# Where VectorE makes the low part of the second weight unit ahead, in a streaming-encoder trunk

### What is the reference?

```python
mod = (cond @ w_ada[l] + b_ada[l])[:, None, :]
sh1, sc1, g1, sh2, sc2, g2 = jnp.split(mod, 6, axis=-1)
u = x * (1.0 + sc1) + sh1
y = mixer(u)                       # ends in "@ w_out" (layer 0) or "@ w_o" (layer 1)
x = layer_norm(ALPHA * x + (1.0 + g1) * y, ln_g[l, 0], ln_b[l, 0])
u = x * (1.0 + sc2) + sh2
h = u @ w_up                       # (256, 2048) @ (2048, 2 * 5504)
y = (gelu(conv(g)) * a) @ w_down   # a, g: the halves of h
x = layer_norm(ALPHA * x + (1.0 + g2) * y, ln_g[l, 1], ln_b[l, 1])
```

### What was edited?

In the stages with a gated tail (out, o, down_a, down_b), the tail runs ahead of the low part of the second unit ahead (`j == own + 1`) instead of behind it. Where a layer norm with a next stage follows (`hold`), the last chunk leaves that low part out, and the layer norm makes it behind the fourth piece of u's low part. These stages' four chunks are written out on VectorE instead of standing in a loop of two.

```diff
-            def steps(key, lo, hi, mid=None, tail=None, more=True, norm=None):
+            def steps(key, lo, hi, mid=None, tail=None, more=True, norm=None, hold=False):
                 ph = PH[key]
+                gated = key[1] in ("out", "o", "down_a", "down_b")
...
                     for j in range(2, own + 2):
+                        if gated and j == own + 1:
+                            tail(c0, i)
+                            if hold and c0 + 2 * i == hi - 1:
+                                continue
                         if j < own or more or c0 != hi - 1:
                             lo_unit(ph, c0, i, j, ph["kts"][j] * NCOL if j < own else UNIT)
...
-                    if tail:
+                    if tail and not gated:
                         tail(c0, i)
...
-                elif norm is not None:
+                elif norm is not None or gated:
                     for c in range(lo, hi):
                         body(lo + (c - lo) % 2, (c - lo) // 2)
...
-            def layer_norm(s, last):
+            def layer_norm(s, last, after=None):
...
                 for v in range(8):
                     u_lo(U_LN[s] + v, slice(2 * v, 2 * v + 2), v % 2)
+                    if v == 3:
+                        lo_unit(PH[after], 0, 0, 1, UNIT)
...
                     steps(down, 0, 4, tail=y_out(down, name == "up_a", name == "up_b"),
-                          more=not (layer == DEPTH - 1 and name == "up_b"))
+                          more=not (layer == DEPTH - 1 and name == "up_b"),
+                          hold=layer < DEPTH - 1 and name == "up_b")
...
-            steps((0, "out"), 0, 4, tail=y_out((0, "out"), True, True))
-            layer_norm(0, False)
+            steps((0, "out"), 0, 4, tail=y_out((0, "out"), True, True), hold=True)
+            layer_norm(0, False, (0, "up_a"))
             mlp(0)
-            layer_norm(1, False)
+            layer_norm(1, False, (1, "qkv"))
...
-            steps((1, "o"), 0, 4, tail=y_out((1, "o"), True, True))
-            layer_norm(2, False)
+            steps((1, "o"), 0, 4, tail=y_out((1, "o"), True, True), hold=True)
+            layer_norm(2, False, (1, "up_a"))
```

### Where does the old version spend its time?

One profiled execution on the slowest core, in us unless ns is written; L12 is line 12 of the kernel. 1 busy time (PEld: TensorE's weight loads), 2 busy tenths in 40 slices (PEclk: granted clock), 3 DMA queues, 4 the chain that ended last, 5 costly groups with the idle time before them and its releaser, 6 DMA issues.

```text
span 2524.2 us, 30811 instructions
## 1 busy us (share of the span) xinstructions
PE 2301.7 (91%) x10449; PEld 1902.9 (75%) x10449; DVE 1746.1 (69%) x1914; ACT 1018.7 (40%) x1005; POOL 0.2 (0%) x4
## 2 busy tenths in 40 slices
PE   1579956989999999999989999998999999999996
PEld 1458744868888888888867887876888888888885
DVE  5966787878776667776768667768778645555455
ACT  0243331345553344443343343533555433444432
POOL 0000000000000000000000000000000000000000
PEclk9689967989999999999989999898999999999998
DMA  7988786857876778776849887577587566555553
GB/s 277 328 298 316 237 267 209 313 204 245 285 261 235 258 246 297 262 260 238 269 172 326 307 293 239 152 261 277 193 292 248 199 195 211 185 183 183 163 192 128
DMA packets 407842, 612.43 MB, mean 243 GB/s; under 512 B 20868, under 2 KB 204860, under 8 KB 405964
## 3 DMA queue, kind: packets, MB, share of 16 engines
q1 hardware_dynamic: 407756, 611.33, 71.2%
HBM read 609.15 MB, written 2.10 MB: 242 GB/s over the span
## 4 chain that ended last, share of the span: by engine, by line
PE 86%; DVE 7%; DMA 3%; ACT 2%; issue 2%; SPq 0%; DVEq 0%; ACTq 0%
PE bank L1125 26%; PE bank L1127 26%; PE bank L1134 26%; DMA ada_w<-in_w_ada 2%; DVE ada_acc L290 2%; PE bank L1199 2%; DVE ada_acc_gla L290 1%; ACT w_hi L468 1%; DVE ada_acc_start L290 1%; PE bank L1156 1%; ACT u_f L620 1%; PE bank L1146 1%; DVE w_lo L725 1%; PE bank L1159 0%; PE bank L1400 0%
## 5 line engine op out<-in xcount | busy, mean ns | idle before, releaser
L725 DVE TENSOR_TENSOR w_lo<-w_raw,w_hi 128x2048 fp32r<-128x2048 f32 x380 | 846.3, 2234 | 531.3 <-ACT w_hi L468 464.4
L468 ACT ACTIVATE w_hi<-w_raw 128x2048 fp32r<-128x2048 f32 x380 | 710.0, 1871 | 969.7 <-PE bank L1127 915.4
L1125 PE MATMUL bank<-w_hi,u_hi 128*128 128x512 f32 (+1 forms) x2304 | 908.8, 396 | 2.1 <-DVE u_lo L1101 1.2
L1127 PE MATMUL bank<-w_hi,u_lo 128*128 128x512 f32 (+1 forms) x2304 | 896.6, 390 | 0.0
L1134 PE MATMUL bank<-w_lo,u_hi 128*128 128x512 f32 (+1 forms) x2304 | 563.5, 387 | 2.3 <-DVE w_lo L725 2.3
L1125 PEld LDWEIGHTS bank<-w_hi,u_hi 128*128 128x128 f32 x2304 | 439.4, 191 | 95.2 <-issue 5.1
L1127 PEld LDWEIGHTS bank<-w_hi,u_lo 128*128 128x128 f32 x2304 | 438.9, 190 | 90.9 <-issue 3.1
L1134 PEld LDWEIGHTS bank<-w_lo,u_hi 128*128 128x128 f32 x2304 | 429.2, 188 | 90.7 <-DVE w_lo L725 3.2
L290 DVE SCALAR_TENSOR_TENSOR ada_acc<-ada_w,silu_c,ada_acc 128x512 f32<-128x512 f32 x555 | 416.5, 751 | 21.4 <-DMA ada_w<-in_w_ada 1.5
L1125 PE MATMUL bank<-w_hi,hid_hi 128*128 128x512 f32 x688 | 270.2, 393 | 0.0
L1127 PE MATMUL bank<-w_hi,hid_lo 128*128 128x512 f32 x688 | 269.4, 392 | 0.0
(11 more groups left out here) (182 smaller groups left out, 1132.7 us busy)
## 6 DMA issues: line engine op xcount, KB each, us to landing
ada_w<-in_w_ada SPq DMA_DIRECT2D x384, 512.0 KB, 5.2
w_raw<-in_w_up SPq DMA_DIRECT2D x344, 512.0 KB, 5.5
w_raw<-in_w_down SPq DMA_DIRECT2D x152, 512.0 KB, 4.8
w_raw<-in_w_qkv SPq DMA_DIRECT2D x96, 512.0 KB, 5.5
w_raw<-in_w_in_ab SPq DMA_DIRECT2D x64, 512.0 KB, 6.3
w_raw<-in_w_out_ab SPq DMA_DIRECT2D x32, 512.0 KB, 6.9
w_raw<-in_w_o SPq DMA_DIRECT2D x32, 512.0 KB, 6.5
w_raw<-in_w_down SPq DMA_DIRECT2D x40, 256.0 KB, 3.7
```

What stands on the lines that cost most here:

```text
L468: nc.scalar.activation(whi[:, u % HL_SLOTS, 0:width], raw[:, u % RAW_SLOTS, 0:width], ACT.Copy).then_inc(w_hi, 1)
L725: nc.vector.tensor_tensor(wlo[:, u % HL_SLOTS, 0:width], raw[:, u % RAW_SLOTS, 0:width], whi[:, u % HL_SLOTS, 0:width].bitcast(f32), ALU.s ...
L1125: nc.tensor.matmul(banks[t][:, 0:width], h[:, kt, t * P:(t + 1) * P], w, start=first and n == 0, stop=False)
L1127: ins = nc.tensor.matmul(banks[t][:, 0:width], l[:, kt, t * P:(t + 1) * P], w, start=False, stop=False)
```

### How long did it take before?

| | before |
|---|---|
| median of 3 runs | 2524.87 us |
| the profiled execution's own span | 2524.2 us |
| TensorE busy | 2301.7 us (91%) |
| VectorE busy | 1746.1 us (69%) |
| ScalarE busy | 1018.7 us (40%) |
| low parts of weight units (L725) | 380 of them, 2234 ns each |
| chain that ended last, by engine | PE 86%, DVE 7%, DMA 3%, ACT 2%, issue 2% |

### Faster or slower?

New time over old: 0.996, so close to no change.

The changed kernel takes 2514.27 us (median of 5 runs, 2513.16 to 2516.67) against 2525.21 us (5 runs, 2524.83 to 2527.1) before. The ratio is 0.996 with a 95% interval of 0.9949 to 0.9971, which is 10.1 us of gain, between 7.3 and 12.9 (10.9 us between the two medians). The profiled execution took 2515.87 us and its span is 2514.0 us.

A forecast was written before the change was run, and what follows sets the result against it. TensorE sets the pace, but at three layer norms it runs out of work and the chain goes through VectorE. Three gains of 2.5 us sum to 7.5 us, other terms nothing, giving 2517.4 us, range 2513.5 to 2520.5.

The forecast's parts named there:

- The step that was mis-sized: At three layer norms: the gate product starts 2.5 us earlier, right after the last low pass; 3 x 2.5 = 7.5 us.
- all that follows moves with it: Behind the gate product at each norm: sum, statistics, norm and transposes move earlier with it, by 2.5 us.
- The moved low part fits: Behind the fourth piece of u: 2.29 us of low part fit into VectorE's 6.13 us idle, costing nothing.
- 2.6 us of slack: At 20 other chunk ends: low part ends about 6.4 us after the chunk, wanted after 9.1 us; nothing moves.
- the way to a slower kernel: At 20 other chunk ends: late low parts or reloads hold TensorE about 0.6 us each, 12 us; 2529 us; chance 0.04.
- the 15 us that the prediction gave such loads: Loads into freed raw slots start some 15 us later at the norms; slots ahead are full, so no term.

### Why the forecast held, and where it was too small

**The cause.** The gain is one low part of a weight unit (2.3 us of VectorE's work for the next stage) taken off the chain at three layer norms, where TensorE has run out of work and waits for VectorE. With that low part left out of the three last chunks, and the old order kept at the 20 other chunk ends, the kernel took 2515.1 us, as little as with the whole change (2514.3); with the low part put back between tail and norm, and all else kept, it took 2523.5 of the 2525.5 us before. In the traces the way from a sub-layer's last low pass (TensorE's last work on the old u) to its first pass on the new u shrinks by 2.67, 3.14 and 2.69 us, 8.5 in all: 7.9 by the low part and its wait, 0.6 by the chunks being written out.

**The step that was mis-sized.** The prediction let the gate product, VectorE's first step behind the last low pass, start 2.5 us sooner at each of three norms, and all else follow: 3 x 2.5 = 7.5 us and 2517.4 us. Timed were 10.1 us (7.3 to 12.9) and 2514.27 us. The path was right: the low part stood between the low pass and the gate product. Two pieces were missing from its term. It took the first norm's 2.5 us for all three, while at the second norm ScalarE's high part, for which the low part waits, ends 0.73 us after the low pass instead of 0.27, so that the gate product was held back 2.93 us longer than after the change, against 2.48 at the other two. The row with that high part (1282.05 + 1.92) stood among the prediction's rows; TensorE's end there (1283.24) did not enter its sum. And it took "all that follows moves with it" as a shift of unchanged length, while the tail got 0.2 us shorter at each norm, since its chunks are no longer in a loop: with the loops alone written out the steps of the tail follow each other after 0.03 us instead of 0.13, and the way from the gate product to the norm's first step takes 3.96 us instead of 4.16. That makes 7.9 + 0.6 = 8.5 us.

**What stays open.** The last 1.6 us up to the timed 10.1 (2.4 up to the 10.9 between the medians) are inside the interval. In the profiled pair of executions they are TensorE's clock coming back at the first unit behind the norm (1.24 us at the first norm, 0.32 at the third), but over the traces of five kernels, 15 norms, that unit takes 9.3 to 11.7 us with no tie to the gap before it. So 8.5 us are shown, and whether the change brings anything beyond them is not settled. On a cold start the Trainium skill ("TensorE: Matmul & The Clock Gate", section "HAM oscillation — how this bites in real kernels") says, of a kernel whose TensorE stood waiting for loads, that when the wait is long enough the clock falls and the next batch starts cold. The traces agree in all 15 norms as to the first work behind the wait, the transposes of u: their third group of four takes 1.08 to 1.09 us each time. The first unit behind them still ran partly cold in 13 norms (granted clock 0.78 to 0.90 over the unit); in the other two it ran at 1.00 throughout, the clock having come back before the fourth group of transposes (0.63 us there, 1.08 to 1.09 in the 13).

**What cost nothing, as forecast.** The moved low part fits where VectorE is idle while TensorE works on the first unit: 2.28 us of the 6.13 idle before, and 2.69 us are still idle behind it (the unit itself was 1.24 us shorter there, by the clock). At the 20 other chunk ends the low part was forecast to end 6.4 us after the chunk, with 2.6 us of slack; the two long stretches that hold 14 of them are as long as before (719.94 us before, 719.95 after; 712.35 both times), and so is the stretch with three more (424.88 and 424.84), so the way to a slower kernel, 0.6 us lost at each end, did not open. The loads behind the low part do start later, as SyncE's own rows show, before and after:

```profile
530.91 2.27 SPq L301 DMA_DIRECT2D w_raw<-in_w_up  x4
```

```profile
528.98 13.53 SPq L301 DMA_DIRECT2D w_raw<-in_w_up  x4
```

The four loads are issued over 13.53 us instead of 2.27, because two of them wait for the raw slot of the moved low part, which is done at 541.41 (539.13 + 2.28). The last is issued 9.3 us later than before (542.51 against 533.18), less than the 15 us that the prediction gave such loads: before the change, too, SyncE did not issue them when the slot came free (525.81, the end of the low part) but from 530.91 on. ScalarE waits for no load of this matrix in either trace, and TensorE's low passes wait no longer than before.

### What carries over to other kernels?

Where an engine with spare time stands on the chain for a short stretch, look at what its queue does there for later use, and move that work behind the chain's step; here 2.3 us of work at three places, with the wait ahead of it, was worth 7.9 us, and moving the same work at 20 places off the chain was worth nothing (2515.1 us without those moves, 2514.3 with them). The Trainium skill ("Perfetto Trace Analysis", section "Optimization Strategies") says that when the matmul engine is idle waiting for others, the ones that block the critical path are to be optimized; this trace agrees, and adds that an order can be enough (VectorE's busy time is 1745.6 us after, 1746.1 before). Price each place from its own rows: the operation that is moved may also have been waiting, and the wait (0.27 to 0.73 us here) goes with it.

### What did the runs show of the hardware?

Dependent VectorE steps of a tail follow each other after 0.13 us where the chunks stand in a loop with addresses and waits from registers, and after 0.03 us where the chunks are written out; over a tail of three pairs, up to a norm's first step, that is 0.2 us (4.16 to 3.96). Whether the addresses or the waits cost it was not separated. In these 15 norms TensorE's granted clock comes back at a moment that shows no tie to the length of the idle gap: the same first unit behind a norm took from 9.28 us (clock 1.00, the upper level throughout) to 11.72 us (0.78), and 9.28 us were seen with the low part still ahead of the norm, where the way from the last low pass to the first pass on the new u was 14.40 us, while with 12.27 us the unit took up to 11.57.
